# Attention by quarters of 128 queries, outputs in one PSUM bank, score visits of three units, and a new order of the first transfers

## The edit

Attention goes by quarters of 128 queries. A block is one pair of 128 keys and 128 queries; the blocks of a stage, in order of head, quarter and key, are cut into score units of four, which may hold blocks of two quarters or heads. A unit has eight QK matmuls of 128 columns (the last unit of a stage may be shorter). The outputs of a quarter, both sub-heads, stand in one bank; `psO` is one bank, and seven are left. Visits are of three units. The planner starts a QK visit when six banks are free and three units are ready, or after a patience of 2 us, and no longer asks for free `Pb` buffers. The epilogue goes by quarters: 128 times, with about the same instructions, each on half the width.

At the start, the first weight load waits on the second tile of x in place of the first; the loads of the second stage's x wait on the weights of V at their third tile; the write-backs of up to seven first weights and of the table `cs_d` come later, and the order of the first projections is another. The planner's model of DMA was changed as well.

```diff
-NBANK, NSLOT, NXT, NXN, NYQ, NP, NSCR, SCW, NSM, NST8 = 6, 7, 4, 3, 5, 4, 7, 514, 12, 4
+NBANK, NSLOT, NXT, NXN, NYQ, NP, NSCR, SCW, NSM, NST8 = 7, 7, 4, 3, 5, 4, 7, 514, 12, 4
-LASTW = 0.7
+LASTW, NEARLY = 0.7, 7
+NO, GROUP = 1, 3
...
-    DMA_RATE = 290.0
-    DMA_LAT = 2600.0
+    DMA_RATE = 300.0
+    DMA_LAT = 2200.0
...
                         if t.kind == "qk":
                             spare = len(self.pools["bank"])
-                            if spare < 3:
+                            if spare < (2 if last_kind == "qk" else 3):
                                 continue
                             if last_kind != "qk" and t.next is not None:
                                 t.first = now if t.first is None else t.first
-                                if (spare < 5 or len(self.pools["P"]) < 2 or t.next.ndep > 1) and now < t.first + t.patience:
+                                u, n = t, 1
+                                while n < self.GROUP and u.next is not None and u.next.ndep <= 1:
+                                    u, n = u.next, n + 1
+                                if (spare < 2 * self.GROUP or n < self.GROUP) and now < t.first + t.patience:
                                     continue
+                        if t.kind == "gate" and len(self.pools["scr"]) < 2 and t is not line[head]:
+                            continue
...
-        psO = es.enter_context(nc.psum_tensor("psO", [128, 2, 512], F32))
+        psO = es.enter_context(nc.psum_tensor("psO", [128, NO, 512], F32))
...
-            dma(lambda: nc.sync.dma_start(out=cs_d, in_=cs_all.rearrange("p j s c -> p j (s c)")), VSET, [(CSD, 0)],
-                1048576, pos, lambda: "csd")
...
-            gate = [0] if not wcur else []
+            gate = [1] if not wcur else []
...
-                if b not in HB_AO:
+                if len(wcur) <= NEARLY and b in HB_V + HB_Q + (HB_CONV + 1,):
+                    early.append((b, v, n, pos))
+                elif b not in HB_AO:
                     write_back(b, v, n, pos)
...
-                first = [(weight(0, b), 0) for b in HB_V][1:] if j == 1 and t == 0 else []
+                first = [(weight(0, b), 0) for b in HB_V][1:] if j == 1 and t == 2 else []
...
-            units = [(h, f, u) for h in range(NH) for f in range(2) for u in range(2 * j + 1 + f)]
+            blocks = [(h, c, kt) for h in range(NH) for c in range(4) for kt in range(4 * j + c + 1)]
+            units = [blocks[i:i + 4] for i in range(0, len(blocks), 4)]
...
-                every = S2 + (P,)
-                for v in every:
-                    v.group = every
+                S2[0].group = S2[1].group = S2
...
-                            bank(S2[n])[:, e * 256:e * 256 + N], lhsT=kT[n * 64:(n + 1) * 64, h, kt * 128:(kt + 1) * 128],
-                            rhs=qT[n * 64:(n + 1) * 64, QT[j].slot, h, (f + 1) * 256 - N:(f + 1) * 256], start=True, stop=True),
+                            bank(S2[n])[:, e * 128:(e + 1) * 128], lhsT=kT[n * 64:(n + 1) * 64, h, kt * 128:(kt + 1) * 128],
+                            rhs=qT[n * 64:(n + 1) * 64, QT[j].slot, h, c * 128:(c + 1) * 128], start=True, stop=True),
...
-                                psO[:, n, q * VW:(q + 1) * VW], lhsT=Pb[:, P.slot, n, e * 256 + (q - r) * 128:e * 256 + (q - r + 1) * 128],
-                                rhs=Vs[:, kt, h * VW:(h + 1) * VW], start=(kt == 0 and q == 0), stop=(kt == 4 * j + 2 * f + q),
+                                psO[:, O.slot, n * VW:(n + 1) * VW], lhsT=Pb[:, P.slot, n, e * 128:(e + 1) * 128],
+                                rhs=Vs[:, kt, h * VW:(h + 1) * VW], start=(kt == 0 and n == 0), stop=(kt == 4 * j + c),
...
-            for v in range((len(units) + 1) // 2 + 1):
+            for v in range((len(units) + GROUP - 1) // GROUP + 1):
                 n0 = len(pl.tasks)
...
-                for h, f, u in units[2 * v:2 * v + 2]:
-                    qk_exp(h, f, u, 0.0)
+                for u in range(GROUP * v, min(GROUP * (v + 1), len(units))):
+                    qk_exp(u, 0.0)
...
-        weave(v0 + q0 + v1 + conv0[:4] + conv1[:4], k0 + q1, 16)
-        weave(conv0[4:6] + conv1[4:6] + twins(conv0[6:], conv1[6:], 2), k1, 0, 6)
+        weave(v0 + conv0[:2] + v1 + conv1[:2], q0, 12)
+        for e in early:
+            write_back(*e, soft=[(H[1].xs[3], 0)])
+        weave(conv0[2:6] + conv1[2:6] + twins(conv0[6:], conv1[6:], 2), k0 + q1 + k1, 0, 12)
...
+        dma(lambda: nc.sync.dma_start(out=cs_d, in_=cs_all.rearrange("p j s c -> p j (s c)")), VSET, [(CSD, 0)],
+            1048576, clk["p"] - 10000.0, lambda: "csd", soft=[(mix0[0], 0)])
```

More of the change, by code:

```diff
@@ L1 @@
 import contextlib
+import itertools
 import math
@@ L84 @@
     PE_OUT = 230.0
-    DMA_RATE = 290.0
-    DMA_LAT = 2600.0
+    DMA_RATE = 300.0
+    DMA_LAT = 2200.0
     AHEAD = 14000.0
     SWITCH = 100.0
+    GROUP = GROUP
     PAIRED = {"ffng": "ffnu", "gate": "go"}
@@ L193, in order @@
         free_at = {e: 0.0 for e in ready}
-        dma_free = {"sp": 0.0, "pool": 0.0}
         now = 0.0
@@ L208, in push, with rates, flow, plan_next @@
             heap_push(heap, (at, seq, what, x))
+        queue = {"sp": [], "pool": []}
+        asof, version = 0.0, 0
+        def rates():
+            both = queue["sp"] and queue["pool"]
+            return {e: self.DMA_RATE * ((0.35 if e == "sp" else 0.65) if both else 1.0) for e in queue}
+        def flow(at):
+            nonlocal asof
+            r = rates()
+            for e, q in queue.items():
+                if q:
+                    q[0][1] -= r[e] * (at - asof)
+            asof = at
+            for e, q in queue.items():
+                while q and q[0][1] <= 1.0:
+                    t = q.pop(0)[0]
+                    t.land = end = at + self.DMA_LAT
+                    for s in t.succ:
+                        if s.after is not t:
+                            push(end + self.SEM, "dep", s)
+                    for v in t.vals:
+                        push(end + self.SEM, "rel", v)
+        def plan_next(at):
+            nonlocal version
+            version += 1
+            r = rates()
+            ends = [q[0][1] / r[e] for e, q in queue.items() if q]
+            if ends:
+                push(at + max(min(ends), 0.01), "flow", version)
         while left or heap:
@@ L280, in order @@
                     if t.dma is not None:
[L281 to L286, removed]
+                        push(end, "issue", t)
+                        for s in t.succ:
+                            if s.after is t:
+                                push(end, "dep", s)
+                        continue
                     for s in t.succ:
-                        if s.after is t and t.dma is not None:
-                            at = now + cost
-                        elif t.eng == "pe" and s.eng == "pe":
+                        if t.eng == "pe" and s.eng == "pe":
                             at = end
@@ L304, in order @@
             while True:
-                if what == "dep":
+                if what == "issue":
+                    flow(now)
+                    queue[x.eng].append([x, float(x.dma)])
+                    plan_next(now)
+                elif what == "flow":
+                    if x == version:
+                        flow(now)
+                        plan_next(now)
+                elif what == "dep":
                     x.ndep -= 1
@@ L445, in build_program @@
         pl = Plan({"bank": NBANK, "scr": NSCR, "yq": NYQ, "P": NP, "ring": NSLOT, "st8": NST8, "ep": 2, "sm": NSM,
-                   "xt": NXT, "xn": NXN, "h8": 2, "qT": 2, ("tab", 0): 1, ("tab", 1): 1, "cs": 1, "psO": 1,
+                   "xt": NXT, "xn": NXN, "h8": 2, "qT": 2, ("tab", 0): 1, ("tab", 1): 1, "cs": 1, "psO": NO,
                    "xt2": 4, **{(n, i): 1 for n in ("big", "big2") for i in range(NFC)},
@@ L571, in build_program, with write_back @@
         wcur = {}
-        def write_back(b, v, n, pos):
+        early = []
+        def write_back(b, v, n, pos, soft=()):
             dma(lambda: nc.sync.dma_start(out=wsc_d[b][:, 0:n], in_=wring[:, v.slot, 0:n]), [(v, 0)], [(WSC, b)],
-                256 * n, pos + 60000.0, lambda: ("cv", v.slot))
+                256 * n, pos + 60000.0, lambda: ("cv", v.slot), soft=soft)
         def weight(p, b):
@@ L776, in attention, with qk_exp @@
             ON[j] = [val(("on2" if j == 1 else "on", h)) for h in range(NH)]
-            units = [(h, f, u) for h in range(NH) for f in range(2) for u in range(2 * j + 1 + f)]
+            blocks = [(h, c, kt) for h in range(NH) for c in range(4) for kt in range(4 * j + c + 1)]
+            units = [blocks[i:i + 4] for i in range(0, len(blocks), 4)]
             PV, OV, YV = {}, {}, {}
-            def cols(f, kt):
-                return 128 if kt == 4 * j + 2 * f + 1 else 256
-            def qk_exp(h, f, u, at):
+            def qk_exp(u, at):
                 S2, P = (val("bank"), val("bank")), val("P")
@@ L786, in qk_exp @@
```

(98 more changed lines are left out.)

## The program it belongs to

```python
h = rmsnorm(x, g_mix)
bc, cc, vc, q, k, va, gc_pre, ga_pre = split(h @ w_in)      # 512 each, the gates 1024
y_c = (bc * causal_dwconv3(cc * vc, conv_w)) @ w_conv_out
q, k = rope(rmsnorm(q)), rope(rmsnorm(k))                   # 4 heads x 2 sub-heads x 64
# block-causal: key chunk (64 positions) <= query chunk
p = softmax(where(mask, q @ k.T / 8, -inf))                 # one p for each sub-head n = 0, 1
y_a = (rmsnorm((p[0] - lam * p[1]) @ va) * (1 - lam_init)) @ w_attn_out   # va: 128 per head
x = x + (sigmoid(gc_pre + bg) * y_c + sigmoid(ga_pre + bg) * y_a) @ w_o
h2 = rmsnorm(x, g_ffn)
g, u = split(h2 @ w_gate_up)                                # 2816 each
out = x + (silu(g) * u) @ w_down
```

## The kernel as it stood

| | |
|---|---|
| time, median of 3 runs | 2175.34 us (2175.11 to 2176.36) |
| the profiled execution's own time | 2176.54 us |
| its span, slowest core | 2174.6 us (cores: 2169.9 to 2174.6) |
| TensorE busy | 2135.9 us, 98% |
| VectorE, ScalarE, GpSimd busy | 971.5, 993.3, 408.2 us |
| granted clock, cores | 0.998 to 1.0 |
| chain that ended last, share of TensorE | 94% |
| QK matmuls of 256 columns (L796) | 2048, 162.9 us busy |
| QK matmuls of 128 columns (L796) | 128, 13.9 us busy |
| PV matmuls of 129 columns (L829) | 4224, 290.4 us busy |
| exps (L807) | 544, 514.3 us busy, 995 ns each |

### Its profile

One profiled execution on the slowest core, in us unless ns is written; L12 is line 12 of the kernel. 1 busy time (PEld: TensorE's weight loads), 2 busy tenths in 40 slices (PEclk: granted clock), 3 DMA queues, 4 the chain that ended last, 5 costly groups with the idle time before them and its releaser, 6 DMA issues.

```text
span 2174.6 us, 42940 instructions; the slowest of 8 cores (2169.9 to 2174.6 us)
## 1 busy us (share of the span) xinstructions
PE 2135.9 (98%) x16416; PEld 1289.3 (59%) x16416; DVE 971.5 (45%) x1866; ACT 993.3 (46%) x1545; POOL 408.2 (19%) x488
## 2 busy tenths in 40 slices
PE   6999999999999999999999999999999999999999
PEld 4455444578556585555855558556586565675547
DVE  5874644362465325643256431454323463213532
ACT  4566321123644425445354454644547545557210
POOL 4951110051232003310033000232001220001000
PEclk9999999999999999999999999999999999999999
DMA  9594696547546347553575533745328453252343
GB/s 235 121 208 116 148 218 154 129 103 222 171 126 186 113 143 226 171 152 105 154 215 165 143 104 120 230 123 178 107 79 253 126 166 109 91 184 81 120 171 119
DMA packets 163797, 330.97 MB, mean 152 GB/s; under 512 B 86672, under 2 KB 87568, under 8 KB 163344
## 3 DMA queue, kind: packets, MB, share of 16 engines
q1 hardware_dynamic: 154672, 296.25, 43.7%
q0 software_dynamic: 8928, 31.99, 9.4%
HBM read 291.48 MB, written 49.81 MB: 157 GB/s over the span
## 4 chain that ended last, share of the span: by engine, by line
PE 94%; DVE 2%; DMA 1%; POOL 1%; issue 1%; ACT 1%; SPq 0%; DVEq 0%; POOLq 0%; ACTq 0%
PE psB L1066 28%; PE psB L922 18%; PE psB L1100 14%; PE psO L829 11%; PE psB L796 7%; PE psB L997 5%; PE psB L1038 4%; PE psB L676 4%; PE psB L757 3%; DMA xt<-x 1%; DMA wring<-wblk 0%; PE psB L612 0%; DMA wsc<-wring 0%; DVE h L616 0%; POOL st L705 0%
## 5 line engine op out<-in xcount | busy, mean ns | idle before, releaser
L807 ACT ACTIVATE Pb<-psB 128x1024 bf16<-128x1024 f32 (+1 forms) x544 | 514.3, 995 | 480.9 <-PE psB L796 480.5
L1066 PE MATMUL psB<-h,wring 128*128 128x512 bf16 (+1 forms) x3040 | 625.9, 364 | 2.0 <-DVE kT L1079 1.3
L1066 PEld LDWEIGHTS psB<-h,wring 128*128 128x128 bf16 x3040 | 289.7, 98 | 308.6 <-issue 21.4
L922 PE MATMUL psB<-h,wring 128*128 128x512 bf16 x1792 | 416.9, 381 | 1.9 <-DVE scr L964 1.4
L829 PEld LDWEIGHTS psO<-Vs,Pb 128*128 128x128 bf16 x4224 | 263.5, 98 | 58.9 <-issue 7.8
L829 PE MATMUL psO<-Vs,Pb 128*128 128x129 bf16 x4224 | 290.4, 220 | 2.7 <-ACT Pb L807 2.7
L922 PEld LDWEIGHTS psB<-h,wring 128*128 128x128 bf16 x1792 | 166.6, 98 | 202.7 <-issue 22.3
L1100 PE MATMUL psB<-wring,big 128*128 128x256 bf16 x2464 | 281.4, 273 | 1.9 <-DVE big L1079 1.0
L1075 DVE SCALAR_TENSOR_TENSOR scr<-scr,psB 128x512 f32<-128x512 f32 (+1 forms) x190 | 123.1, 648 | 347.9 <-ACT scr L1073 347.6
L1100 PEld LDWEIGHTS psB<-wring,big 128*128 128x128 bf16 x2464 | 235.7, 98 | 42.2 <-issue 15.1
L1073 ACT ACTIVATE scr<-psB 128x512 f32<-128x512 f32 (+1 forms) x190 | 107.5, 566 | 235.3 <-PE psB L1066 230.8
(11 more groups left out here) (118 smaller groups left out, 1740.5 us busy)
## 6 DMA issues: line engine op xcount, KB each, us to landing
wring<-wsc SPq DMA_DIRECT2D x348, 512.0 KB, 4.3
wring<-wblk POOLq DMA_DIRECT2D x58, 512.0 KB, 8.8
wsc<-wring SPq DMA_DIRECT2D x58, 512.0 KB, 5.3
xt<-x SPq DMA_DIRECT2D x56, 512.0 KB, 7.3
out<-xt SPq DMA_DIRECT2D x28, 512.0 KB, 5.1
wring<-wsc SPq DMA_DIRECT2D x24, 384.0 KB, 3.5
Vs<-x SPq DMA_DIRECT2D x4, 512.0 KB, 20.2
qT<-x SPq DMA_DIRECT2D x4, 512.0 KB, 13.7
```

The lines of the kernel that those rows point to most:

```text
L807: return act_ns(2 * w), [(lambda: A.activation(out=Pb[:, P.slot, :, 0:w], in_=psB[:, a:a + 2, 0:w], func=AF.Exp, scale=0.125), [(S2[0], 0) ...
L922: subs.append((lambda kc=kc: PEE.matmul(bank(B), lhsT=wring[:, W.slot, :].rearrange("p (k c) -> p k c", k=8)[:, kc, col * 128:(col + 1) * ...
L1066: subs.append((lambda kc=kc, gu=gu, B=B: PEE.matmul(bank(B)[:, 0:n], lhsT=wring[:, W.slot, :].rearrange("p (k c) -> p k c", k=8)[:, kc, gu ...
```

## A guess before measuring

The prediction took TensorE to bound the kernel, busy 2135.9 of 2174.6 us. Visits -19, narrow pairs +7 and the start -3 summed to -15 us: 2160 us, between 2147 and 2182 us, faster by over 0.2% with 0.76.

## On the chip

New time over old: 1.0064, so slower.

The changed kernel takes 2190.1 us (2189.0 to 2190.2) against 2175.3 us: slower by 14.8 us, a ratio of 1.0064 with the 95% interval 1.005 to 1.0078. In some runs of this study the cores of one die show a lower granted clock; comparisons leave those out, and where a few cores show it to a smaller degree, the text names the runs it uses.

A forecast was written before the change was run, and what follows sets the result against it.

The forecast's parts named there:

- -19 us for the visits: Attention on TensorE: score visits fall from 272 or more to 179, each saving about 0.2 us of changeover, 19 us saved.
- +7 for the pairs: Score matmuls: 2112 narrow pairs at about 57 ns take 120 us against 115 us, adding 5 to 10 us.
- the named way to the other side: Score matmuls: narrow pairs in a row may not hide weight loads; at 80 ns each they cost 169 us, making 2210 us.
- the -3 us of the start: First 20 us, with 16 us of TensorE idle time: write-backs moved out of the way return 2 to 4 us.
- The step that failed: Attention: TensorE idles almost only before 110 us and at the end, so the change is read from its time per visit.
- banks that are seldom free together: Score visits: a smaller risk that six of seven banks are seldom free together, so visits come short of three units.
- the 12 that visits and pairs promise: Attention on TensorE: the forecast's -19 us for fewer score visits and +7 us for narrow pairs, taken together.

## Looking back

### Why the prediction was wrong

The prediction was 2160 us, faster; measured were 2190.1 us, slower by 14.8 us.

The price of the attention on TensorE was right. It put 0.2 us of changeover on each score visit and 57 ns on each narrow pair (a pair of score matmuls of 128 columns, one for each sub-head), -19 us for the visits and +7 for the pairs. Visits fell by 88, a narrow pair takes 55 ns, and the work got about 14.5 us cheaper at full clock. With visits of two units in place of three, 72 visits more, the part after the first output projection took 13.0 us longer. So the named way to the other side, narrow pairs at 80 ns that do not hide their weight loads, did not come about (its 2210 us leaves out the -3 us of the start; with it, it is 2207).

The step that failed is the first: that TensorE's idle time lies at both ends, "so what the change gives or takes in the attention is read from TensorE's own time per visit, not from waits". That the kernel before hardly waits between 110 and 2130 us (8 of its 38.7 us of idle time) says nothing about the kernel after, when the same edit changes what holds the banks. The change gave score units their two PSUM banks without a `Pb` buffer (one of four, which the exp writes and the output matmuls read) and let them come by threes. **The largest single cause of the loss that a run isolates is this: in the first two stages scores hold six of the seven banks, for 8.5 and 12.7 us at a time, because their exps wait for a `Pb` buffer, and the dense work is left with one bank.** TensorE idles 9.6 us between 110 and 160 us instead of 0.1; 6.9 us of that end when a bank of the dense work has been read, and the granted clock falls to 0.90. Binding the banks to the buffer again in those two stages alone, three lines, took the idle time from 110 us to the first output projection from 12.6 to 7.7 us, and the kernel from 2190.1 to 2183.8 us: about half of the loss. With visits of two units, where scores mostly hold four banks, that idle time fell to 6.5 us, and the first output projection started 10.2 us earlier.

What keeps the `Pb` buffers back is most likely the queue of small quarters through one output bank: with a second output bank in those stages no exp waited for an output matmul any more, where nine had waited. But that bank came out of the seven, and the kernel took 2190.7 and 2193.3 us, no less. So a shortage of banks can make TensorE wait in another way too, and freeing the exps alone is no cure.

The prediction did name banks that are seldom free together, but only as visits that come short of three units. The dearer side is the opposite: the visits of three do come, and then the dense work has a single bank.

The clock was left out of the sum. It cost about 6.6 us of full speed more than before, 5 us of it between 110 and 160 us, where TensorE had begun to wait.

The moved first transfers were priced at -3 us, and the first 60 us did lose idle time, from 22.6 to 18.1 us in the mean of the cores. From 60 to 110 us half of that came back (4.4 to 6.6 us), and moved alone, with attention as before, the start gained nothing up to 110 us (27.0 and 26.7 us of idle time). What it brings on later was not priced: alone it made the kernel 2192.5 us. In a late core the table's late store delays its read-back, GpSimd waits 10.45 us for it, and with it the epilogue behind it; TensorE waits 7.28 us there. With the store put back alone no kernel was run, so the rest of the 16 us by which that core is late is open. The new attention alone took 2194.2 us. The two do not add, and how they share the 14.8 us is open.

Some 6 to 8 us over the kernel before are left when the buffer is bound again, and 7.7 us of idle time are left before the first output projection, where the kernel before has 0.1. Of these 3.0 us end with the last multiply of an epilogue, which the transposes of the outputs wait for. That the many small epilogues make this rest, or the order that comes of the planner's new model of DMA, are rivals that no run takes out.

After the first output projection the same step failed once more. TensorE's busy time fell there by 10.4 us, close to the 12 that visits and pairs promise, but its idle time rose by 8.4 us, so that only 2.0 us came of it. Waits that end with an exp make 2.1 of the 8.4 us; for the rest no cause was tested.

### What to carry to other kernels

When a rule for taking buffers is loosened, follow each resource to its next holder: an operation that may take a scarce bank before its own output has a place will hold it while it waits, and the engine that runs dry is another one. A trace in which the bottleneck hardly waits speaks for the old order, not for the new. And before a store is moved later, look for its read-back, and for what stands behind the reader in its engine's order.

### What the runs showed of the hardware

A short multiply of VectorE (L911, 128x128 float32 to bfloat16, median 285 ns) took up to 1.24 us where a multiply of GpSimd ran beside it. VectorE, then GpSimd, in the changed kernel:

```profile
123.86 1.24 DVE L911 TENSOR_SCALAR yq<-scr,ep 128x128 bf16<-128x128 f32 x1
...
128.45 1.17 DVE L911 TENSOR_SCALAR yq<-scr,ep 128x128 bf16<-128x128 f32 x1 [0.44 <-POOL ep L909]
```

```profile
123.87 1.15 POOL L1008 TENSOR_TENSOR big<-scr,big 128x512 bf16<-128x512 f32 x1
...
128.39 1.15 POOL L1008 TENSOR_TENSOR big<-scr,big 128x512 bf16<-128x512 f32 x1
```

Both ended within 0.1 us of the GpSimd operation's end. By the records the multiply starts 0.01 us before the GpSimd operation in the first pair, and 0.06 us after it in the second. The Trainium skill, in "SBUF — State Buffer", section "SBUF: two separate sides", says that VectorE in its two-port modes and GpSimd share a port pair by an exclusive lock, and that the one that comes second blocks for the whole instruction; the second pair agrees with it, and the first as far as 0.01 us can order the two. That this multiply runs in a two-port mode no run shows. Not every GpSimd operation does it: beside the power L752, of 1.6 us, the same multiply took 275 to 286 ns, six times. The change had turned this multiply from a form with two tensor inputs into one with a scalar. In all it is a small term, 7 of 128 are long and the mean is 314 ns; but the two shown lie in the stretch from 124 to 130 us, where TensorE waits for VectorE, and hold VectorE up by 1.8 us.

Also unexpected: in one run of the kernel with the moved start alone, cores of the same program ended between 2171.8 and 2190.8 us. The wait for the read-back was 2.4 us in the earliest and 9.4 and 10.5 us in the two latest; in between the order is not strict (9.1 us in a core that ended at 2180.9 us, 6.6 us in one at 2186.2 us).
